# A hybrid decoder step: query and key norms in pairs, exponentials behind them, dense matmuls before the input arrives

**Profile.** The page is one execution under the profiler, slowest core; times in us unless marked ns, Lnnn a source line. Parts: engine busy times, 40 slices in busy tenths (PEclk is TensorE's granted clock), DMA queues, the critical chain, the costliest instruction groups (busy, mean ns, idle before and its releaser), DMA issues.

```text
span 1565.5 us, 23507 instructions
## 1 busy us (share of the span) xinstructions
PE 1531.1 (98%) x8904; PEld 1342.8 (86%) x8904; DVE 1279.2 (82%) x1285; ACT 1039.8 (66%) x967; POOL 104.2 (7%) x155
## 2 busy tenths in 40 slices
PE   8999999999999999999999999999999999999995
PEld 7899999999999998888888888888888888888883
DVE  6886555787446868999889889889889889889897
ACT  5874335676335447778778778778778778777772
POOL 3106000011000011000000000000000000003100
PEclk9999999999999999999999999999999999999998
DMA  9747605698545539999999999999999999999990
GB/s 290 241 138 275 236 15 188 202 300 283 188 162 190 188 110 373 376 380 383 386 376 374 386 375 373 389 373 378 389 373 371 391 373 377 387 378 373 411 399 28
DMA packets 227447, 476.67 MB, mean 304 GB/s; under 512 B 9692, under 2 KB 69100, under 8 KB 227081
## 3 DMA queue, kind: packets, MB, share of 16 engines
q1 hardware_dynamic: 216040, 435.66, 76.6%
q0 software_dynamic: 11344, 40.12, 7.5%
HBM read 449.74 MB, written 26.24 MB: 304 GB/s over the span
## 4 chain that ended last, share of the span: by engine, by line
PE 89%; DVE 5%; ACT 4%; issue 2%; DMA 0%; DVEq 0%; SPq 0%; ACTq 0%
PE bank L2136 13%; PE bank L2132 12%; PE bank L2133 12%; PE bank L392 12%; PE bank L2161 11%; PE bank L398 6%; PE bank L2167 5%; PE bank L1996 2%; DVE low L357 2%; ACT high L352 2%; PE bank L2144 2%; PE bank L1817 1%; DVE xf L1542 1%; PE bank L2001 1%; PE bank L1833 1%
## 5 line engine op out<-in xcount | busy, mean ns | idle before, releaser
L357 DVE TENSOR_TENSOR low<-raw,high 128x2048 fp32r<-128x2048 f32 x405 | 920.7, 2289 | 147.9 <-ACT high L352 145.3
L352 ACT ACTIVATE high<-raw 128x2048 fp32r<-128x2048 f32 x405 | 775.5, 1918 | 299.1 <-PE bank L2136 92.1
L2132 PE MATMUL bank<-high,xgh 128*128 128x512 f32 x896 | 353.8, 395 | 0.4 <-DVE xgl L1548 0.4
L2133 PE MATMUL bank<-high,xgl 128*128 128x512 f32 x896 | 349.5, 390 | 0.0
L2136 PE MATMUL bank<-low,xgh 128*128 128x512 f32 x896 | 241.3, 391 | 0.9 <-DVE low L357 0.5
L2136 PEld LDWEIGHTS bank<-low,xgh 128*128 128x128 f32 x896 | 167.5, 188 | 39.9 <-DVE low L357 4.6
L2132 PEld LDWEIGHTS bank<-high,xgh 128*128 128x128 f32 x896 | 168.3, 188 | 34.5 <-issue 0.5
L2133 PEld LDWEIGHTS bank<-high,xgl 128*128 128x128 f32 x896 | 168.3, 188 | 33.9
L392 PE MATMUL bank<-xhb,high 128*128 128x266 f32 (+1 forms) x752 | 158.0, 292 | 0.0
L392 PE MATMUL bank<-xlb,high 128*128 128x266 f32 (+1 forms) x752 | 155.0, 287 | 0.0
L2161 PE MATMUL bank<-high,hth 128*128 128x512 f32 x448 | 139.5, 392 | 0.0
(11 more groups left out here) (417 smaller groups left out, 1554.8 us busy)
## 6 DMA issues: line engine op xcount, KB each, us to landing
raw<-in_moe_w_gu_dram SPq DMA_DIRECT2D x224, 1024.0 KB, 6.5
raw<-in_moe_w_down_dram SPq DMA_DIRECT2D x112, 1024.0 KB, 6.6
raw<-in_ffn_w_gu_dram SPq DMA_DIRECT2D x22, 1024.0 KB, 5.1
raw<-in_gdn_w_in_dram SPq DMA_DIRECT2D x16, 1024.0 KB, 8.7
tok<-zeros POOLq DMA_DIRECT2D x26, 512.0 KB, 18.1
raw<-in_sc_w_in_dram SPq DMA_DIRECT2D x12, 1024.0 KB, 5.0
raw<-in_ffn_w_down_dram SPq DMA_DIRECT2D x11, 1024.0 KB, 4.9
s<-in_state_gdn_S_dram POOLq DMA_DIRECT2D x8, 512.0 KB, 6.5
```

Of the source, the lines that this page charges most:

```text
L352: eng.activation(high[:, n % SPLIT, :], raw[:, n % RAW, :], ACT.Copy).then_inc(high_ready, 1)
L357: eng.tensor_tensor(low[:, n % RAW, :], raw[:, n % RAW, :], high[:, n % SPLIT, :].bitcast(F32), ALU.subtract).then_inc(low_ready, 1)
L2132: pe.matmul(out, xgh[:, 4 * kh + k, :], wh[:, k, :], start=kh + k == 0, stop=False)
L2133: pe.matmul(out, xgl[:, 4 * kh + k, :], wh[:, k, :], start=False, stop=False)
```

**Timings so far.**

| | us |
|---|---|
| median of 3 runs | 1566.19 (1565.75 to 1566.3) |
| the profiled execution | 1567.19 |
| its span, first to last instruction | 1565.5 |
| PE busy | 1531.1 (98%) |
| DVE busy | 1279.2 (82%) |
| ACT busy | 1039.8 (66%) |

**Task.**

```python
proj = x @ w_in                       # 1024 x (3*1024 q,k,v + 1024 z + 16 a,b)
qkv_c, new_buf = causal_dwconv(qkv, conv_buf, conv_w)      # 4 taps
qkv_c = jax.nn.silu(qkv_c)
q = l2_normalize(q) * (GDN_DK ** -0.5)    # x * rsqrt(sum(x*x) + eps), per head of 128
k = l2_normalize(k)
g = -jnp.exp(a_log) * jax.nn.softplus(a + dt_bias)
beta = jax.nn.sigmoid(b)
...
decay_mask = jnp.exp(jnp.where(tril, gcum_i - gcum_j, -inf))
a_mat = strict(k*beta @ k.T * decay_mask);  qk = tril(q @ k.T * decay_mask)
```

**Patch.**

1. *Start.* `xsnat` (sample rows of x) has 128 rows, which DVE sets to zero first; SP's transfer of its 8 rows waits for that. DVE sets a piece of `high` to ones, and PE multiplies it with itself 11 times at 512 columns before it waits for x. The third transpose of each set is 128 by 128 like the others.
2. ACT makes all of `xh` before `high` of slot 0, and copies six of the eight tiles of `xres`, which DVE did.
3. *Norms.* `squares` has room for two groups and lies where `zgate` will. Squares are made in ACT's iterations 2, 4, 7 and 8, summed by PE after slot 4, in the middle of slot 6, after slot 9 and in the middle of slot 10. Logarithms and exponentials of groups 0 and 1 are together in iteration 5, those of 2 and 3 in iteration 9. DVE multiplies at the end of iterations 6, 7, 10 and 11.
4. *Behind them.* ACT's decay exponentials all go to iteration 12. The products of keys and queries go one slot later each (after 11, 12, 13, 14), and DVE's work on them goes to iterations 12 (with both `decay_masks`), 13, 14 and 15.

The core of the diff:

```diff
-        xsnat = place("xsnat", [8, D], at=tt_at)
+        xsnat = place("xsnat", [128, D], at=tt_at)
...
-        squares = place("squares", [128, 4, NP], at=t_at + 12 * D)
+        squares = place("squares", [128, 8, NP], at=region + 4 * QT * N)
...
+        def group(g):
+            return squares[:, 4 * (g % 2):4 * (g % 2) + 4, :]
...
-            sp_.dma_start(xsnat[:, :], x_sample[:, 0, :]).then_inc(x_in, 16)
+            sp_.wait_ge(acc_ready, 1)
+            sp_.dma_start(xsnat[0:NS, :], x_sample[:, 0, :]).then_inc(x_in, 16)
...
-                if k == 3:
-                    split_high(act, 0)
+            split_high(act, 0)
+            for k in range(2, KT):
+                act.wait_ge(xl_ready, k + 1)
+                act.activation(xres[:, k, :], bank[k][:, 0:N], ACT.Copy).then_inc(acc_ready, 1)
...
-                if n in (2, 4, 6, 8):
-                    g = (n - 2) // 2
+                if n in (2, 4, 7, 8):
+                    g = (2, 4, 7, 8).index(n)
                     act.wait_ge(silu_done, 4 * g + 4)
-                    if g:
-                        act.wait_ge(qk_ready, g)
-                    act.activation(squares[:, :, :], qkv[:, 4 * g:4 * g + 4, 0:NP], ACT.Square).then_inc(sq_ready, 1)
+                    if g == 0:
+                        act.wait_ge(gate_ready, NCH + 1)
+                    if g >= 2:
+                        act.wait_ge(qk_ready, g - 1)
+                    act.activation(group(g), qkv[:, 4 * g:4 * g + 4, 0:NP], ACT.Square).then_inc(sq_ready, 1)
...
-                if n in (3, 5, 7, 9):
-                    g = (n - 3) // 2
+                if n in (5, 9):
+                    pair = (0, 1) if n == 5 else (2, 3)
                     act.preload_act_table_set("natural_log_exp_and_others")
-                    for i in range(2):
-                        act.wait_ge(sq_psum, 2 * g + i + 1)
-                        act.activation(squares[:, 2 * i:2 * i + 2, :], bank[4 + 2 * (g % 2) + i][:, :]
-                                       .rearrange("p (t i) -> p t i", t=2), ACT.Ln, bias=eps[:, 0:1]).then_inc(sq_log, 1)
+                    for g in pair:
+                        for i in range(2):
+                            act.wait_ge(sq_psum, 2 * g + i + 1)
+                            act.activation(group(g)[:, 2 * i:2 * i + 2, :], bank[4 + 2 * (g % 2) + i][:, :]
+                                           .rearrange("p (t i) -> p t i", t=2), ACT.Ln, bias=eps[:, 0:1]).then_inc(sq_log, 1)
+                    for g in pair:
+                        act.wait_ge(sq_log, 2 * g + 2)
+                        act.activation(group(g), group(g), ACT.Exp, scale=-0.5).then_inc(sq_inv, 1)
+                    if n == 5:
...
-                    if n == 7:
-                        for c in range(NCH):
-                            act.wait_ge(d_ready, c + 1)
-                            act.activation(DM[:, c, :, :], DM[:, c, :, :], ACT.Exp).then_inc(e_ready, 1)
...
                         act.activation(ssq[:, :, :], ssq[:, :, :], ACT.Exp, scale=-0.5).then_inc(sq_inv, 1)
-                        act.wait_ge(d_ready, 3)
-                        step(act.activation(kd[:, :, :], kd[:, :, :], ACT.Exp))
-                        step(act.activation(egl[:, :], gB[:, :, NP - 1], ACT.Exp))
-                        step.wait()
-                        act.activation(gB[:, :, :], gB[:, :, :], ACT.Exp).then_inc(eg_ready, 1)
...
                 if n == QT // 2:
                     act.wait_ge(sconv_done, 2)
                     act.activation(qkv[:, 16:24, NP:N], qkv[:, 16:24, NP:N], ACT.Silu).then_inc(ssilu_done, 1)
+                    act.preload_act_table_set("natural_log_exp_and_others")
+                    for c in range(NCH):
+                        act.wait_ge(d_ready, c + 1)
+                        act.activation(DM[:, c, :, :], DM[:, c, :, :], ACT.Exp).then_inc(e_ready, 1)
+                    act.wait_ge(d_ready, 3)
+                    step(act.activation(kd[:, :, :], kd[:, :, :], ACT.Exp))
+                    step(act.activation(egl[:, :], gB[:, :, NP - 1], ACT.Exp))
+                    step.wait()
+                    act.activation(gB[:, :, :], gB[:, :, :], ACT.Exp).then_inc(eg_ready, 1)
+                    act.wait_ge(gate_in, 64)
+                    act.activation(aS[:, :, :], aS[:, :, :], ACT.Exp).then_inc(aS_ready, 1)
...
+            dve.memset(xsnat[:, :], 0.0).then_inc(acc_ready, 1)
+            dve.memset(high[:, SPLIT - 1, 0:640].bitcast(F32), 1.0).then_inc(acc_ready, 1)
             for k in range(KT):
                 dve.wait_ge(xh_ready, k + 1)
-                step(dve.tensor_copy(xres[:, k, :], bank[k][:, 0:N]))
+                if k < 2:
+                    step(dve.tensor_copy(xres[:, k, :], bank[k][:, 0:N]))
...
-                if n in (4, 6, 8, 10):
-                    normalise(n // 2 - 2)
...
+                if n == 6:
+                    normalise(0)
                 if n == 7:
+                    normalise(1)
                     sample_conv(0, 16)
-                if n == 8:
-                    decay_masks(0)
-                if n == 9:
-                    decay_masks(1)
...
+                if n == 10:
+                    normalise(2)
                 if n == 11:
+                    normalise(3)
                     sample_conv(16, 24)
+                if n == 12:
+                    for c in range(NCH):
+                        decay_masks(c)
                     key_products(0)
...
-                if n == 12:
...
+                if n == 13:
                     key_products(1)
-                if n == 13:
+                if n == 14:
...
                     query_products(0)
-                if n == 14:
+                if n == 15:
                     query_products(1)
...
+            pe.wait_ge(acc_ready, 2)
+            for i in range(11):
+                pe.matmul(bank[KT - 1][:, :], high[:, SPLIT - 1, 0:128], high[:, SPLIT - 1, 128:640], start=True, stop=True)
...
-                pe.transpose(bank[k][:, NP:N], xsnat[:, ks], ident[0:8, 0:8]).then_inc(xT_psum, 1)
+                pe.transpose(bank[k][:, NP:NP + 128], xsnat[:, ks], idn).then_inc(xT_psum, 1)
...
                 dense_slot(pe, n, 2 * (n % 2), xh, xl, x_arrives if n == 0 else None,
-                           (lambda t, h: decode(2 * n - 24 + t, h)) if n >= 12 else None)
+                           (lambda t, h: decode(2 * n - 24 + t, h)) if n >= 12 else None,
+                           half=(lambda: square_sums(1 if n == 6 else 3)) if n in (6, 10) else None)
...
-                if n in (3, 5, 7, 9):
-                    if n == 5:
-                        pe.wait_ge(gcol_ready, 1)
-                        pe.wait_ge(taps_ready, 3)
-                    square_sums((n - 3) // 2)
-                if n == 9:
+                if n in (4, 9):
+                    square_sums(0 if n == 4 else 2)
...
-                if n == 10:
+                if n == 11:
                     pe.wait_ge(qk_ready, 3)
                     pe.wait_ge(sq_log, 9)
                     products(0, 8).then_inc(kk_psum, 1)
-                if n == 11:
+                if n == 12:
                     pe.wait_ge(qk_ready, 4)
                     products(1, 8).then_inc(kk_psum, 1)
-                if n == 12:
+                if n == 13:
                     pe.wait_ge(at_ready, 2)
                     products(0, 0).then_inc(qkp_psum, 1)
-                if n == 13:
+                if n == 14:
                     pe.wait_ge(at_ready, 4)
                     products(1, 0).then_inc(qkp_psum, 1)
```

More of the change, by code:

```diff
@@ L756, in _ @@
                     act.activation(ssq[:, :, :], qkv[:, 0:16, NP:N], ACT.Square).then_inc(sq_ready, 1)
-                if n in (3, 5, 7, 9):
-                    g = (n - 3) // 2
+                if n in (5, 9):
+                    pair = (0, 1) if n == 5 else (2, 3)
                     act.preload_act_table_set("natural_log_exp_and_others")
-                    for i in range(2):
-                        act.wait_ge(sq_psum, 2 * g + i + 1)
-                        act.activation(squares[:, 2 * i:2 * i + 2, :], bank[4 + 2 * (g % 2) + i][:, :]
-                                       .rearrange("p (t i) -> p t i", t=2), ACT.Ln, bias=eps[:, 0:1]).then_inc(sq_log, 1)
+                    for g in pair:
[7 more added lines that the diff above has]
+                    if n == 5:
+                        act.wait_ge(gcol_ready, 1)
+                        act.activation(nbe[:, :, :], gcol[:, :, 0, :], ACT.Exp).then_inc(nbe_ready, 1)
                     if n == 9:
@@ L1065, in normalise @@
                 if g < 2:
-                    dve.scalar_tensor_tensor(v, v, 128 ** -0.5, squares[:, :, :], ALU.mult, ALU.mult).then_inc(qk_ready, 1)
+                    dve.scalar_tensor_tensor(v, v, 128 ** -0.5, group(g), ALU.mult, ALU.mult).then_inc(qk_ready, 1)
                 else:
-                    dve.tensor_tensor(v, v, squares[:, :, :], ALU.mult).then_inc(qk_ready, 1)
```

(10 more changed lines are left out.)

7 lines of the change are left out of this document (removed).

**After the run.** The kernel needs nearly the same time, 0.48% more.

The changed kernel took 1574.34 us, median of 5 runs (1571.86 to 1577.15); the kernel before took 1566.19 beside it. The ratio is 1.0048, 95% interval 1.0036 to 1.0060: slower by 8.1 us. Forecast were 1571.1 and a range of 1565 to 1575. The sign and the range hold; the sum had 4.9 of the 8.1 us.

The account below looks back on a forecast made before the run. PE's own work was taken as the bound, busy 1531.1 of 1565.5 us. Terms 0.8 + 1.2 + 1.2 + 1.7 = +4.9 us gave 1571.1 us against the runs' median of 1566.19, range 1565.0 to 1575.0.

Parts of the forecast that it names:

- The start: Slot 0 starts about 1 us sooner, but slots 2 to 4 wait for convolutions: worth nothing further on.
- First pair: Norms of groups 0 and 1: PE 3.4 us ahead at slot 5, lead gone by waits before slots 9 and 10.
- Second pair: products(0, 8) behind slot 11 wait 3.7 us for normalise(2) in DVE's iteration 10: +0.8 us, range -0.9 to +1.9.
- The clock, 1.2: PE's slow clock about the 3.7 us wait near 101: +1.2 us, between 0 and 1.7.
- The tail, 1.2: After slot 14, DVE's low part, TT and mask products delay the recurrence's first transposes: +1.2 us, 0.5 to 2.
- GpSimd, 1.7: GpSimd's product with gB overlaps DVE's last low part: +1.7 us, between 0 and 2.8.
- gain kept: Rival, chance 0.11: DVE's iterations 6 to 10 don't hold PE up, tail covered; 4.7 us come back, 1561.5.
- one end only: Rival, chance 0.20: lead and waits balance until slot 12, clock holds, only the tail costs: +1.5, 1567.7.
- third rival: Rival, chance 0.03: warm-up fails, transposes or split wait leave PE slow in slot 0; +0.4 on the forecast, 1571.5.

Follow-up runs that it names:

- changed_conv_first: Changed kernel with only copies and convolution of slot 0 put ahead of the split of slot 2's weights: 1574.21 us, ratio 1.0045 to the kernel before.
- gb_later: Changed kernel with GpSimd's product with gB released by the last TT operation, not beside DVE's last low part: 1569.96 us, ratio 1.0023.
- first_pair_left: Changed kernel with normalise(2) and (3) ahead of iteration 10's convolution and TT at the end of iteration 13; first pair unmoved: 1564.64 us, ratio 0.9985.
- second_pair_head: Changed kernel with normalise(2) and normalise(3) ahead of the convolution of DVE's iteration 10: 1568.84 us, ratio 1.0016.
- norms_alone: Changed kernel with the start of the kernel before, so parts 3 and 4 alone: 1576.11 us, ratio 1.0053.
- conv_first: Changed kernel, norm pairs heading iterations 6 and 10, TT ending 13, slot 0's copies and convolution ahead of slot 2's weight split: 1562.29 us, ratio 0.9972.

**Why the prediction was right in sign and short in size.**

1. *The start is worth nothing.* Right within the noise: ratio 1.0002 alone. But I had expected full clock from it, and slot 2 at 30.5. In the profile that execution's slot 2 came at 32.81, because its weights landed 2.3 us later than before and DVE's low part of slot 2 stands ahead of the convolution of slot 0. I took the landing of the earlier trace rows's execution as fixed.
2. *First pair: the wait of 1.95 goes and slot 5 ends at 57.5.* Right where the start was on time: 57.43 in changed_conv_first, 57.7 in gb_later, 61.8 in the changed kernel's profile. PE waited 1.32 and 0.59 before slots 9 and 10 (forecast 1.4 and 0.9), and moving these norms gave about 1.6 back by medians (first_pair_left, with overlapping intervals).
3. *Second pair: PE waits 3.7 for normalise(2).* Right in kind, 2.9 us in each of the six profiles that have this order. DVE's normalise(2) started at 106.51, and its order was the cause (second_pair_head). The term itself, +0.8 at slot 12, was too large: with one set of products less ahead, slot 12 was due at 115.0, and after taking off what the slow clock cost it came 0 to 0.4 us late in the three profiles in which slot 2 began before 31.3.
4. *The clock, 1.2.* This is the term that was short. At products(0, 8) the clock fell in four of six profiles, not in the changed kernel's and gb_later's. From the start of these products to the end of slot 12 it took 11.5 us in those two, 12.9 in changed_conv_first and 14.3 in norms_alone: a fall cost 1.4 to 2.8 there, where I had bounded it by 1.7. And I gave no price to a second fall, behind the wait before TT. It came in each profile that had this wait. There the stretch from slot 15 to 16 went from 87.66 us (kernel before, its start) to between 91.99 and 93.58, 4.3 to 5.9 more for a wait of 2.8: 1.5 to 3.1 us are the clock's.
5. *The tail, 1.2, and GpSimd, 1.7.* Right: they sum to 2.9 and the wait is 2.85. Taking GpSimd's product away cut it to 1.22, 1.6 less. Here GpSimd started first, at 143.71, DVE at 144.31, and DVE's low part ended 1.64 late for 1.77 us of overlap, nearly as if it had waited for GpSimd's product to end. The Trainium skill (SBUF — State Buffer, Who interferes with whom) says that whichever starts first holds the shared ports for its whole instruction and the other blocks; this row agrees, as the earlier trace rows did not.

In changed_conv_first, whose execution had the start that I assumed, the steps can be added up: slot 12, with a set of products less ahead of it, ends at 116.32, where 116.71 less 1.7 was due, 1.3 late (forecast 2.0, with the clock; all of the 1.3 is the clock's, by point 4); slot 15 ends at 150.27 instead of 148.88 us, then 2.85 of waiting, 1.8 of slow clock. That is +6.1 at the end of slot 16; the profiled times differ by 7.1 (1574.26 and 1567.19). The last 0.9 us aren't the change's work in the projection: PE's lag stays at 6.1 until 1518 and grows to 7.0 by 1527 us, among the last expert's products, where PE waits for a low part once (the row is of its waits from 1490 us on). The same wait stands in three other profiles, of kernels with either start, and not in the changed kernel's:

```profile
PE bank L2160 <- DVE low L357: 0.4, 1, 0.4
```

So what failed is one step: I charged the slow clock once, at the first long wait, and not at the second. That the range held is partly luck, since none of its bounds had a place for the second fall, and the too large +0.8 made up for some of it.

The rival "gain kept" asked for normalise(2) by 101; it ended at 107.7, and in changed_conv_first, where PE was earliest, at 103.4. The rival "one end only" fell with the wait at both ends, though the clock held in PE's wait at 105 in the changed kernel's profile, which was its test. What the third rival describes, slot 0 slow after the wait for the split, came in seven of ten profiles with the 11 products; what it costs stays under what these runs can tell. The parts pay once DVE's order is mended: conv_first is 4.4 us below the kernel before, close in size to the 4.7 us that its waits and slow clock cost; that they are the same microseconds isn't shown.

**What to carry to other kernels.**

When work moves from one place of a queue to another, look for the engine's idle gaps in the trace and put it there: DVE sat idle for 2.7 us ahead of iteration 10's convolution and for 7.7 us ahead of the last low part, and the change put its norms and TT just behind these gaps. Price a new wait of PE with the slow clock that may follow: here, where it came, it cost another 1.4 to 3.1 us behind waits of 1.2 to 2.9. And read a landing time of a DMA as one draw of several: one profile does not tell whether a few us at the start belong to the change.

**What was unexpected of the hardware.**

- After PE's waits of 2.8 to 2.9 us the clock did not always fall: at 105, in four of six profiles; before TT, in five of five. After 1.22 us before TT it fell too (gb_later). It fell within the wait or up to 1.3 us behind its end, and the slow stretches lasted 3.4 or 6.8 us.
- With the 11 dense products the clock was up at 5.6 to 8.4 us (7.7 in the changed kernel's profile, 16.3 in the kernel before). But PE then waited 2.3 to 3.7 us for the split of slot 0, and in seven of the ten profiles that have these products the clock fell again, at 12.4 to 14.7 us, for 3.4 us: slot 0 ran slowly after all, in six of them from 0.5 to 1.5 us behind its first product. In the three where it stayed up, it fell at the wait before slot 2 instead.
- The weights of slot 2 landed between 22.6 and 25.6 us in the fourteen profiles; within the four that have the old order of SP's queue, 23.3 to 25.4.
